# Opening transfers on two queues, and the first two token tiles projected half by half

## What was changed

SyncE issues no longer the identity and the two rows of the norm (gain, bias) ahead of the weights; ScalarE issues them, ahead of the load of its function table. TensorE does tiles 0 and 1 in the order first half of 0, turn of 1, first half of 1, second half of 0, turn of 2, second half of 1, turn of 3. ScalarE rounds piece 1 between the two affine halves of tile 1 and VectorE makes its residue between the two splits; the statistics and norms of tiles 2 and 3 stand behind both.

```diff
--- before.py
+++ after.py
@@ -382,10 +382,6 @@
             for hf, landed in ((0, first_x), (1, x_in[0])):
                 cols = slice(hf * HALF, (hf + 1) * HALF)
                 sp.dma_start(F(x_page(0))[:, cols], x_t[0][:, cols]).then_inc(landed, 16)
-            sp.dma_start(ident[:, :], c_ident).then_inc(ident_in, 16)
-            sp.dma_start(rows0[0:KD, :], ln0_g.rearrange("(k q) -> k q", q=P)).then_inc(cols0_in, 16)
-            sp.dma_start(rows0[KD:2 * KD, :], ln0_b.rearrange("(k q) -> k q", q=P)).then_inc(cols0_in, 16)
-
             name, _, k, at, n = PIECES[0]
             for half, landed in ((0, first_w_landed), (1, w_landed[0])):
                 if half:
@@ -531,30 +527,35 @@
                 for k in ks:
                     ins = turn(pair[2][:, k * P:(k + 1) * P], F(x_page(0) + k * P, P), ident[:, :])
                 ins.then_inc(turned, 1)
-            for t in range(TT):
+            def hg_values(t, hf):
+                pe.wait_ge(h_lo, 2 * t + 1 + hf)
+                for k in range(4 * hf, 4 * hf + 4):
+                    w = W["hi"] + hf
+                    if (t, k) == (0, 2):
+                        pe.wait_ge(w_lo_pool, 1)
+                    ins = three(bank[t % 4], x_tile(A_XH, t, k), x_tile(A_XL, t, k), w_part(w, k % 4, False, all_cols),
+                                w_part(w, k % 4, True, all_cols), k == 0, k == KD - 1)
+                if hf == 1 and t < OWN:
+                    ins.then_inc(v_done, 1)
+                elif hf == 1:
+                    ins.then_inc(w_used, 2)
+
+            pe.wait_ge(w_lo_dve, 1)
+            hg_values(0, 0)
+            turn_tokens(1)
+            hg_values(1, 0)
+            have(1)
+            hg_values(0, 1)
+            turn_tokens(2)
+            hg_values(1, 1)
+            turn_tokens(3)
+            for t in range(2, TT):
                 if t >= 4:
                     pe.wait_ge(v_out, t - 3)
-                for k in range(KD):
-                    w = W["hi"] + k // 4
-                    if (t, k) == (0, 0):
-
-                        pe.wait_ge(w_lo_dve, 1)
-                    elif (t, k) == (0, 2):
-                        pe.wait_ge(w_lo_pool, 1)
-                    elif (t, k) == (0, 4):
-                        have(w)
-                    if k % 4 == 0:
-                        pe.wait_ge(h_lo, 2 * t + 1 + k // 4)
-                    ins = three(bank[t % 4], x_tile(A_XH, t, k), x_tile(A_XL, t, k), w_part(w, k % 4, False, all_cols),
-                                w_part(w, k % 4, True, all_cols), k == 0, k == KD - 1)
-                    if t == 0 and k == 2:
-                        turn_tokens(1)
-                    elif k == 7 and t + 2 < TT:
-                        turn_tokens(t + 2)
-                if t < OWN:
-                    ins.then_inc(v_done, 1)
-                else:
-                    ins.then_inc(w_used, 2)
+                hg_values(t, 0)
+                hg_values(t, 1)
+                if t + 2 < TT:
+                    turn_tokens(t + 2)
 
 
             def turn_keys(n):
@@ -868,6 +869,9 @@
         def _(act):
             A = nc.scalar.activation
             count = [0]
+            act.dma_start(ident[:, :], c_ident).then_inc(ident_in, 16)
+            act.dma_start(rows0[0:KD, :], ln0_g.rearrange("(k q) -> k q", q=P)).then_inc(cols0_in, 16)
+            act.dma_start(rows0[KD:2 * KD, :], ln0_b.rearrange("(k q) -> k q", q=P)).then_inc(cols0_in, 16)
             nc.scalar.preload_act_table_set("natural_log_exp_and_others")
 
             def own_step(ins):
@@ -928,10 +932,14 @@
             act.wait_ge(z_turned, 1)
             affine(0, 1)
             rstd_estimate(1)
+            act.wait_ge(z_turned, 2)
+            affine(1, 0)
             weights_high(1)
-            for t in range(1, TT):
-                if t in (1, 2):
-                    rstd_estimate(t + 1)
+            affine(1, 1)
+            rstd_estimate(2)
+            for t in range(2, TT):
+                if t == 2:
+                    rstd_estimate(3)
                 act.wait_ge(z_turned, t + 1)
                 affine(t, 0)
                 affine(t, 1)
@@ -1223,11 +1231,15 @@
             tokens_stats(1)
             tokens_split(0, 1)
             tokens_norm(1)
+            tokens_split(1, 0)
             weights_low(1)
-            for t in range(TT):
-                if t:
-                    tokens_split(t, 0)
-                    tokens_split(t, 1)
+            tokens_split(1, 1)
+            for t in (2, 3):
+                tokens_stats(t)
+                tokens_norm(t)
+            for t in range(2, TT):
+                tokens_split(t, 0)
+                tokens_split(t, 1)
                 if t + 2 < TT:
                     tokens_stats(t + 2)
                     tokens_norm(t + 2)
```

## The computation

```python
h = layer_norm(x, ln0_g, ln0_b)                       # x: 1024 tokens x 1024 features
proj = jnp.einsum('bsd,dn->bsn', h, w_in[i])
(hg_q, hg_f, hg_i, hg_g, fx_q, fx_k, fx_v, fx_f, gate_a, gate_b) = jnp.split(proj, split_at, axis=-1)
y_a = hgrn2_branch(hg_q, hg_f, hg_i, hg_g, lb, hg_norm_g[i])
y_b = fox_branch(fx_q, fx_k, fx_v, fx_f, fox_fb[i])
merged = (jax.nn.sigmoid(gate_a) * jnp.einsum('bsc,cd->bsd', y_a, w_a[i])
          + jax.nn.sigmoid(gate_b) * jnp.einsum('bsc,cd->bsd', y_b, w_b[i]))
mix = jnp.einsum('bsd,de->bse', merged, w_o[i])
h = layer_norm(DEEPNORM_ALPHA * h + mix, ln1_g[i], ln1_b[i])
ff = jnp.einsum('bsf,fd->bsd', jnp.square(jax.nn.relu(jnp.einsum('bsd,df->bsf', h, w_ff1[i]))), w_ff2[i])
ple = jax.nn.sigmoid(jnp.einsum('bsd,de->bse', h, w_pg[i])) * jnp.einsum('bsp,pd->bsd', p[i], w_p[i])
h = layer_norm(DEEPNORM_ALPHA * h + ff + ple, ln2_g[i], ln2_b[i])
```

## Where the time went without the edit

| | |
|---|---|
| measured, median of 3 | 467.62 us (466.67 to 468.05) |
| the profiled execution's own time | 465.68 us |
| its span, slowest of 8 cores | 463.9 us |
| PE, DVE, ACT busy | 421.7 (91%), 340.0 (73%), 241.5 us (52%) |
| turn of tile 1, eight transposes, from 19.59 us | 1.97 us |
| turn of tile 2, from 25.54 us | 1.04 us |
| affine of half a tile, four drains | 1.50 us |
| split of half a tile, copy and subtraction | 0.43 + 0.69 us |
| tile 2: start of statistics to end of norm | 21.78 to 25.35 us (3.57) |
| 24 matmuls of tile 1, from 26.50 us | 5.83 us |

### One profiled run, no edit

How to read it: one execution, slowest core, us unless ns; L and a number is a source line. 1 busy time by engine, 2 the same in 40 slices (tenths; PEclk the granted TensorE clock), 3 DMA queues, 4 the chain that set the end, 5 groups by cost and what they waited for, 6 DMA issues and landing times.

```text
span 463.9 us, 5518 instructions; the slowest of 8 cores (459.6 to 463.9 us)
## 1 busy us (share of the span) xinstructions
PE 421.7 (91%) x2203; PEld 352.4 (76%) x2203; DVE 340.0 (73%) x435; ACT 241.5 (52%) x295; POOL 18.6 (4%) x16
## 2 busy tenths in 40 slices
PE   1799999998999999999999879988868999999993
PEld 1588887887889999988888768866656777788882
DVE  3887770677895481298206999977989899999865
ACT  3475660634673332257106667643755576687750
POOL 0200000420000000000000230000000000000000
PEclk9999999999999999999999999989989999999998
DMA  7986005000470600092004999874799999999501
GB/s 198 309 257 193 0 1 181 1 0 0 121 247 2 183 1 2 0 260 103 1 0 125 299 303 336 293 233 135 211 324 295 317 338 307 332 311 338 217 0 45
DMA packets 40137, 79.11 MB, mean 171 GB/s; under 512 B 3352, under 2 KB 3752, under 8 KB 40112
## 3 DMA queue, kind: packets, MB, share of 16 engines
q1 hardware_dynamic: 40112, 78.77, 55.0%
HBM read 78.24 MB, written 0.52 MB: 170 GB/s over the span
## 4 chain that ended last, share of the span: by engine, by line
PE 56%; DVE 31%; issue 6%; ACT 4%; DMA 2%; SPq 1%; DVEq 0%; ACTq 0%
PE pair L479 49%; DVE fast L1161 12%; DMA plain<-in_w_in 2%; DVE fast L1413 2%; DVE plain L1278 2%; DVE mx L1461 2%; DVE fast L1412 2%; PE pair L522 2%; DVE plain L1432 2%; PE pair L617 1%; DVE plain L1548 1%; DVE plain L1547 1%; DVE fast L1535 1%; PE pair L734 1%; PE pair L571 1%
## 5 line engine op out<-in xcount | busy, mean ns | idle before, releaser
L479 PE MATMUL pair<-fast 128*128 128x512 f32 (+2 forms) x1656 | 360.4, 375 | 11.9 <-DVE fast L1161 4.3
L479 PEld LDWEIGHTS pair<-fast 128*128 128x128 f32 x1656 | 287.1, 191 | 69.4 <-issue 7.5
L1161 DVE TENSOR_TENSOR fast<-plain,fast 128x2048 fp32r<-128x2048 f32 (+1 forms) x66 | 149.9, 2294 | 12.3 <-ACT fast L886 12.1
L886 ACT CAST fast<-plain 128x2048 fp32r<-128x2048 f32 (+1 forms) x66 | 125.4, 1910 | 48.9 <-PE pair L479 37.6
L920 ACT ACTIVATE plain<-pair,cols 128x128 f32<-128x128 f32 x64 | 23.2, 465 | 10.7 <-PE pair L522 10.5
L1412 DVE CAST fast<-fast 64x512 fp32r<-64x512 f32 x16 | 8.8, 551 | 23.9 <-PE pair L479 23.4
L1063 ACT COPY plain<-pair 128x1024 f32<-128x1024 f32 x4 | 4.1, 1014 | 23.3 <-PE pair L479 23.3
L734 PEld LDWEIGHTS pair<-plain 128*128 128x128 f32 x128 | 15.5, 192 | 0.7
L1266 DVE TENSOR_SCALAR plain<-plain,omlb,lb 128x1024 f32<-128x1024 f32 x4 | 3.2, 812 | 16.9 <-ACT plain L897 16.9
L734 PE MATMUL pair<-plain 128*128 128x64 f32 x128 | 15.1, 271 | 0.0
L891 ACT ACTIVATE rstd<-mv,eps 128x1 f32<-128x1 f32 x10 | 3.1, 310 | 21.2 <-DVE mv L1171 10.1
(11 more groups left out here) (173 smaller groups left out, 351.3 us busy)
## 6 DMA issues: line engine op xcount, KB each, us to landing
plain<-in_w_ff SPq DMA_DIRECT2D x32, 1024.0 KB, 15.9
plain<-in_w_in SPq DMA_DIRECT2D x19, 1024.0 KB, 11.7
plain<-in_w_o SPq DMA_DIRECT2D x4, 1024.0 KB, 16.8
plain<-in_w_pg SPq DMA_DIRECT2D x4, 1024.0 KB, 15.2
plain<-in_x SPq DMA_DIRECT2D x7, 512.0 KB, 14.0
plain<-in_w_in SPq DMA_DIRECT2D x2, 1040.0 KB, 9.7
plain<-in_w_a SPq DMA_DIRECT2D x2, 1024.0 KB, 19.1
plain<-in_w_b SPq DMA_DIRECT2D x2, 1024.0 KB, 15.7
```

The lines of the kernel that those rows point to most:

```text
L479: ins = mm(o, stationary, moving, start=first and i == 0, stop=last and i == 2)
L886: nc.scalar.copy(R(w_hi_at(w), n), F(w_lo_at(w), n)).then_inc(w_hi, 1)
L1161: V.tensor_tensor(R(w_lo_at(w), cut), F(w_lo_at(w), cut), R(w_hi_at(w), cut).bitcast(F32), ALU.subtract).then_inc(w_lo_dve, 1)
```

## A guess before measuring

TensorE was taken to bound most of the span, the weights its opening; tile 2, begun at about 36.2 instead of 32.96 us, is 3.2 us late, so 467.6 + 3.2 = 470.8 us, range 468.4 to 472.8.

## Measured

The kernel needs nearly the same time, 0.4% more.

Timed beside each other, 20 executions of each, the kernel after takes 468.20 us in the median and the kernel before 466.47; the ratio is 1.004, 95% interval 1.0028 to 1.0052, that is 1.3 to 2.4 us more. In the experiments with tile 0 in the gap and with the gap filled, nearly all executions were disturbed, those of the kernel before too (medians of 475.2 to 476.4 us all round, with the cores of a die at a mean granted clock of about 0.94), so that of those only the openings of their traces are compared and the spans of cores whose mean clock stayed at 0.97 or more.

What follows compares the result with a forecast made beforehand.

Steps and rivals of the forecast that it cites:

- the gap on TensorE: After tile 1's turn, TensorE waits for the affine and split of tile 1's first half until about 23.5: 2.7 us.
- the late norm of tile 2: Behind piece 1 and both splits of tile 1, it ends at 31.4 instead of 25.4 us; TensorE waits 1.8 us.
- GpSimd's residue ends: At the opening, GpSimd finishes the weights' residue at 15.9 us, against 17.05 before.
- from there to tile 2: On TensorE, from the end of tile 1's turn at 20.8 us to tile 2 at about 36.2: 15.4 us.
- All weight landings come 1.2 us earlier with the earlier issue: At the opening, the first half is issued at 1.64 instead of 2.86 us, and every weight landing gains 1.2 us.
- Six matmuls at 0.48 us and a turn of 1.97 us behind GpSimd's residue: On TensorE, six slow matmuls end at 18.8 us and the turn of tile 1 at 20.8.
- Tile 2 begins at 32.96 us in the kernel before: Baseline on TensorE: tile 2 at 32.96 us before, so beginning at about 36.2 is 3.2 us late.
- If the gap keeps more matmuls slow, 472 us: Slower case on TensorE: the gap keeps twelve more matmuls slow, and the kernel takes 472 us.
- Nearly all of the delay stays to the end: After tile 2's start, work and buffers follow TensorE, so nearly all of the 3.2 us stays in the kernel's time.
- The sketch of a faster end: Landings 3 us earlier and fast matmuls (0.24 us) before tile 1's turn move the chain up 4 us: about 466.5 us.

## Afterwards

### Why the prediction had the direction and missed the size

Forecast were 470.8 us (468.4 to 472.8) from a base of 467.6, 3.2 us more; measured were 468.2 us, and a ratio of 1.004 (1.0028 to 1.0052), about 1.9 us more. Slower was right, and so were the two causes named, the gap on TensorE and the late norm of tile 2; the size was two thirds too large and the time fell 0.2 us under the range. Of the 2.6 us between 470.8 and 468.2, 1.15 lie in the base: it was the median of three executions, and the twenty timed beside the kernel after gave 466.47. The other 1.4 us or so lie in the 3.2.

**The main cause of the measured loss, shown.** It is the order by halves on TensorE, with the orders of ScalarE and VectorE that go with it. TensorE turns tile 1 and then wants the first half of that same tile, which ScalarE and VectorE have yet to drain and split: it idles 2.78 us on every core, where the old order had matmuls of tile 0. And tile 2's norm stands behind piece 1 and both splits of tile 1: it ends at 29.37 us (median of cores) instead of 24.36. Tile 2, the third token tile, begins at 34.01 instead of 31.96 us. With the order alone, and the three transfers left on SyncE, the kernel was 1.0038 times the kernel before (1.0015 to 1.0062); with the transfers moved alone it was 0.9973 times (0.9949 to 0.9997). With piece 1 treated ahead of tile 1 on ScalarE and VectorE, tile 2 began at 33.21 us and the ratio was 1.0012 (0.9988 to 1.0036); with the second half of tile 0 put back into the gap on top of that, it began at 31.41 us, no later than in the kernel before, and the cores whose granted clock stayed at 0.97 or more took 0.7 us less in the mean than such cores of that kernel. Counted from the end of tile 1's turn, so that landings drop out, tile 2 begins 14.82 us later in the kernel after, 13.60 with piece 1 first, 12.40 with the gap used as well and 11.78 in the kernel before: the place of piece 1 and TensorE's own order cost 1.2 us each, and the last 0.6 us were not separated. With the gap filled by spare matmuls instead, which kept the granted clock up, it was 12.90: there the lower clock behind the idle stretch was 0.7 of TensorE's 1.2 us.

The forecast of 3.2 us and the 2.05 us by which tile 2 really moved, split at the same two points. The forecast was set against core 6 of the kernel before, its last; the other columns are medians of eight cores.

| | core 6 before | forecast | change forecast | median before | median after | change |
|---|---|---|---|---|---|---|
| GpSimd's residue ends | 17.05 | 15.9 | -1.15 | 16.12 | 15.40 | -0.72 |
| from there to the end of tile 1's turn | 4.51 | 4.9 | +0.4 | 4.06 | 3.79 | -0.27 |
| from there to tile 2 | 11.40 | 15.4 | +4.0 | 11.78 | 14.82 | +3.04 |
| tile 2 begins | 32.96 | 36.2 | +3.2 | 31.96 | 34.01 | +2.05 |

Step by step:

- *A gap of 2.7 us behind the turn of tile 1, for an affine (gain and bias, on ScalarE) of 1.50 and a split (on VectorE) of 0.43 + 0.69.* Right: 2.78 us.
- *The norm of tile 2 moves behind piece 1 and both splits, and holds TensorE.* Right: forecast 10.6 us behind the end of tile 1's turn (20.8 to 31.4), measured 10.2 (19.14 to 29.34, core 2). The wait it leaves TensorE, forecast at 1.8 us, was 1.5 us on the three cores at full clock and 0 to 0.3 us on the other five, whose matmuls were slower. The rest of the way, turn, twelve matmuls and turn, took 4.6 us instead of 4.8.
- *All weight landings come 1.2 us earlier with the earlier issue.* Too much. With the transfers moved alone, the first half was rounded at 9.20 us in the median against 9.09, the second at 12.34 against 12.62. In the kernel after it was 9.02 and 11.91; with the issues where they were and the order new, 9.54 and 13.13, so that about 0.5 us of such a difference is one execution against another. An issue 1.2 us earlier moved the first half by nothing that shows. The second half, on which the forecast's sum rests, did come earlier: GpSimd's residue of it ended at 15.85 us in the median with the transfers moved alone and at 15.40 in the kernel after, against 16.12 before, so 0.3 to 0.7 us instead of 1.2, and in all six traces with the transfers moved its median was under 16.0 us, in the two without at 16.12 and 16.63. The Trainium skill says in "DMA: Bandwidth & Descriptors", section "Issuing engines are not separate DMA queues", that transfers of different issuers end on the same engines and interleave, and that only the issuer's time is saved. The trace agrees for the first half: 1.2 us saved at the issue, none that shows where it was rounded. And in the kernel after, the second half of the first tokens, with the small transfers and the earlier weights now beside it (which of the two slows it was not separated), has its statistics start at 5.40 us in the median (5.96 with the transfers moved alone), against 4.45 before and 4.69 with the order alone. This step made the forecast smaller, not larger.
- *Six matmuls at 0.48 us and a turn of 1.97 us behind GpSimd's residue.* Wrong. This is the term of the sum that was furthest off. It is 3.6 us on core 2 (15.51 to 19.14) instead of 4.9: 2.1 us for the six matmuls instead of 2.9, so that most already ran at the fast rate, 0.4 us of waiting for the norm of tile 1, which the forecast left out, and 1.09 us for the turn. The slow values were those of core 6 before; on cores 0, 2, 3 and 5 of the same trace the turn took 1.09 to 1.10 us as well.
- *Tile 2 begins at 32.96 us in the kernel before.* Wrong as a baseline. Core 6 was the last of eight; the others began at 31.5 to 32.6 us. Its slow first matmuls and slow turn (the granted clock reads 1.00 there) were carried into the forecast of the new order, while in the stretch behind them this core was 0.4 us quicker than the median (11.40 against 11.78). With the forecast's own 15.4, which was 0.6 us too long, that made 4.0 us where 3.04 was measured. The late baseline by itself made the delay 1.0 us smaller, and so hid part of the errors above by luck.
- *If the gap keeps more matmuls slow, 472 us.* The clock did fall: on five of eight cores of the kernel after, the granted clock went to 0.50 at the gap and 24 matmuls took 7.1 to 7.4 us, not 6.0. It cost next to nothing, since the norm of tile 2 came no earlier. (With the order alone it did cost on one core, where the clock stayed low longer: the 24 matmuls took 8.63 us and the turn of tile 2 came at 32.30 us, 1.06 behind the norm.) TensorE on core 3 of the kernel after, where the clock stayed up:

```profile
17.79 1.10 PE L518 MATMUL pair<-ident,plain 128*128 128x128 f32 x8 [0.17 <-DVE plain L1214]
21.67 5.99 PE L475 MATMUL pair<-fast 128*128 128x512 f32 x24 [2.78 <-DVE fast L1222]
29.14 1.09 PE L518 MATMUL pair<-ident,plain 128*128 128x128 f32 x8 [1.48 <-DVE plain L1214]
```

The 24 matmuls are done in 5.99 us and then TensorE waits 1.48 us for the norm; the turn of tile 2 is at 29.14 us, against 29.40 on core 2, whose turn of tile 1 had ended 0.25 us later.

- *Nearly all of the delay stays to the end.* Right: 2.05 us at tile 2, 1.3 to 2.4 us at the end.

Added up: the forecast had tile 2 at 36.2 us, and the median core began it at 34.01, 2.2 us sooner. Of these, 1.1 us are the six matmuls and the turn (4.9 against 3.79), 0.6 the way from there to tile 2 (15.4 against 14.82) and 0.5 GpSimd's residue (15.9 against 15.40; it was taken from the last core's 17.05). The baseline of 32.96 us, 1.0 us later than the median, takes 1.0 of that back, which leaves 3.2 us of delay forecast where 2.05 were measured. So the step that failed is the size of terms of the sum, first of all the matmuls and the turn, which were read from one slow core.

The sketch of a faster end gives 466.8 us by its own sum (470.8 less 4), not 466.5, and didn't come about: the turn was faster, but the landings were not 3 us earlier.

Not settled is whether moving the transfers is worth more than the 0.3 us that the trace shows at tile 2; the interval of its time, 0.1 to 2.4 us, leaves that open.

### What to carry to other kernels

When one engine turns data, two others drain and split it and the first then consumes it, put other work of the first engine behind the turn; here that was the other half of the previous tile, and asking for the fresh half at once cost 2.78 us on every core. Before splitting work by halves to spare one wait, follow the next tile's statistics through the engines' new orders: the delay of the norm held TensorE 1.5 us on the cores at full clock, and the wait for the residue of piece 1 that the old order had was 0.4 to 0.9 us on four cores and none on the others. And take a baseline milestone from all cores, since here they were 1.4 us apart, which is most of the 2.05 us looked for; an issue moved 1.2 us earlier moved one landing by 0.3 to 0.7 us and another by nothing that shows.

### What the runs showed of the hardware

- An idle stretch of 2.78 us on TensorE, right behind the eight transposes of a turn (1.0 to 1.5 us), was enough to bring the granted clock down, on some cores: five of eight in the kernel after, six with the new order alone, four with piece 1 of the weights ahead of tile 1; the clock stayed at 0.50 for about 3 us, on two cores for 6 to 7 (24 matmuls in 8.56 and 8.63 us). With tile 0's matmuls in the gap it fell on one core of eight in each of two executions, with 1.8 and 1.9 us idle, and not on another with 2.55. With 11 spare matmuls in the stretch it stayed at 1.00 on all eight, and so it did between 19 and 33 us in the kernel before, with no such stretch. The Trainium skill, in "TensorE: Matmul & The Clock Gate", section "HAM oscillation — how this bites in real kernels", describes a clock that falls back to half rate when TensorE waits for data between groups of matmuls. The traces agree that such a wait does it, but 2.78 us were enough on 15 of 24 cores, where the waits of the page's example are about 3 to 5 us.
- The same work meets a clock that differs from core to core, so a wait that is hidden on one core (1.48 us to spare) is not on another. With piece 1 ahead of tile 1 this spread the start of tile 2 from 31.8 to 35.3 us.
- Three small transfers, 72 KB together, on a second queue, and with them the weights issued 1.2 us earlier: the second statistics of tile 0 started at 5.40 us (median of cores, kernel after) and 5.96 (only the transfers moved) instead of 4.45, and the weights behind were not rounded earlier in their first half (9.02 and 9.20 against 9.09 us) and 0.7 and 0.3 us earlier in their second.
